# Filler matmuls ahead of TensorE's waits in the attention and recurrence stages

## The chip, the cores and the metric

The kernel runs on the 8 cores of one Trainium2 chip, one batch element a core, with no exchange between them. The time is that of the slowest core in device microseconds. The chip's two dies have four cores each.

## The reference

One decoder layer with two head groups side by side, then cross attention and a gated feed-forward part. What the change touches is the first half: sliding-window attention with sinks, and a chunked gated recurrence.

```python
h = rms_norm(x, norm_mix)
q_a, k_a, v_a, q_r, f_r, i_r, g_r = split(h @ w_in)
# A: 8 heads, 2 key/value heads of 64, window 128, partial rotary
scores = einsum('bnqhgd,bnkhd->bnhgqk', qb, kb) * 64 ** -0.5      # own block and the one before
probs  = softmax(concat([where(valid, scores, -inf), sink]))[..., :-1]
att    = rms_norm(einsum('bnhgqk,bnkhd->bnqhgd', probs, vb), att_out_gain)
# R: 4 heads of 128, chunks of 64 tokens
f = lb + (1 - lb) * sigmoid(f_logit); key = 1 - f; g = log(f); b = cumsum(g)
o = (q * exp(b)) @ state + scores(q, key, b) @ v
state = exp(b_last) * state + (key * exp(b_last - b)).T @ v
rec = rms_norm_head(o) * hg_out_gain * silu(g_r)
x = x + concat([att, rec]) @ w_out
x = x + cross_attention(rms_norm(x), rms_norm(mem))               # 256 memory tokens
x = x + (silu(gate) * up) @ w_down                                # hidden 2816
y = rms_norm(x, norm_final)
```

x has 2048 tokens of 1024 numbers a core. Matmuls are in bf16 with f32 sums.

## The kernel before

Activations lie transposed: 128 features on the partitions, tokens along the free side, in four groups (`g`) of 512 tokens. A weight unit is a [128, 1024] tile in a ring of eight slots that GpSimd's queue fills as slots are released. A projection (`proj_T`) is eight matmuls of 128x128 weights by 512 tokens into one PSUM bank.

The kernel is one straight list of instructions. `Ctx.op` records each one for its engine in the order in which it is called; it looks up which earlier instructions wrote or read the same tiles or banks (`_deps`), and puts a wait ahead of the instruction for each engine whose count has not been waited for yet (`_wait`, with `es.seen`). So each engine works off its own list in order, and a wait stops all that stands behind it. A recorded wait says only that the order has not been made sure of before; at run time it may long be fulfilled. `mm` is the helper that issues every matmul (L258 in the profile, while L262 is `act`, L266 `acopy`, L269 `vtt`, L279 `vstt`).

The attention stage goes over 16 blocks (`n`) of 128 queries. For each, `swa_front(n + 1)` makes four scores in banks 0 and 1 by turns (two for the first block), each followed by an exp on ScalarE and a mask on VectorE; `swa_tail_a(n)` takes four Ln and an Exp of the denominators in bank 5 and multiplies bank 4 by the result on VectorE; `swa_pv(n + 1)` multiplies the probabilities by V (bank 4) and by ones (bank 5), one half of the array's columns for each key head; `swa_tail_b(n)` squares, sums with ones (bank 6) and normalises. Between blocks stand pieces of the next group's projections: in the first block of a group the angle tables (VectorE, and a Sin on ScalarE) and two projections with rotation, in the second two more, in the third the keys and V, in the fourth nothing. A rotation is a copy of the projection on ScalarE, a matmul by a shuffle matrix (bank 3), two products and a sum on VectorE.

The recurrence stage takes 16 turns (4 heads by 4 groups). A turn is the part B of one (head, group) with the projections (part A) of the next between: `hgB_T` transposes the decayed keys (bank 7, bf16, `PST`), `hgA_F` projects the forget gate, followed by Tanh on ScalarE and a scan and a reciprocal on VectorE, `hgB_U` makes the eight state updates (banks 4 and 5), `hgB_A` the scores (bank 6), `hgA_Q` and `hgA_G` project, `hgB_REC` runs the eight chunk states in sequence on VectorE, each copied by ScalarE, `hgA_V` projects the values (bank 3), `hgB_O` makes the outputs (bank 6) and `hgB_N` squares, sums with ones (bank 4) and normalises.

The output projection, the cross attention and the feed-forward part follow.

Of the kernel before, what the change touches and what calls it, by code (L numbers as in the profile page):

```python
# [5 lines left out]
F32 = mybir.dt.float32  # L6
BF16 = mybir.dt.bfloat16
# [6 lines left out]
G = 512  # L14
# [3 lines left out]
EPS = 1e-6  # L18
NPRM = 64
THIRDS = [list(range(0, 8)), list(range(8, 15)), list(range(15, 22))]  # L20

U_XK = 0
U_XV = 8
# [10 lines left out]
def _ffn_units():  # L34
    lst = []
    for t, J in enumerate(THIRDS):
        for j in J:
# [11 lines left out]
def _unit_cols(u):  # L49
    if u >= U_FFN:  # L50
        kind, t, _ = FFN_UNITS[u - U_FFN]
        if kind == "down":
            return len(THIRDS[t]) * 128
    return 1024
# [12 lines left out]
class Ctx:  # L67
# [73 lines left out]
    def dma(self, queue, semname, out, in_, reads=(), writes=()):  # L141
# [9 lines left out]
        self._record(tok, reads, writes)  # L151
        return tok

    def alias(self, newkeys, oldkeys):
        toks = {}
        for k in oldkeys:
            st = self.keys.get(k)
            if st is None:
                continue
            cand = list(st[1].values())  # L160
            if st[0] is not None:
                cand.append(st[0])
            for t in cand:
                if t[0] not in toks or toks[t[0]][2] < t[2]:
                    toks[t[0]] = t
        for k in newkeys:
            st = self.keys.setdefault(k, [None, {}])
            for sid, t in toks.items():
                if sid not in st[1] or st[1][sid][2] < t[2]:
                    st[1][sid] = t  # L170
# [6 lines left out]
def build(dbg=None, stop=None):  # L177
    nc = bass.Bass("TRN2", target_bir_lowering=False)
    C = Ctx(nc)
# [13 lines left out]
    HT = nc.alloc_sbuf_tensor("HT", [128, 8, S], BF16)  # L193
# [5 lines left out]
    CB = nc.alloc_sbuf_tensor("CB", [128, 6, 128], BF16)  # L199
# [12 lines left out]
    S32 = nc.alloc_sbuf_tensor("S32", [128, 2, 128], F32)  # L212
    EBL = nc.alloc_sbuf_tensor("EBL", [128, 2, 8], F32)
    ES = nc.alloc_sbuf_tensor("ES", [128, 4], F32)
    PS = [nc.alloc_psum_tensor("PS%d" % i, [128, G], F32) for i in range(7)]
    PST = nc.alloc_psum_tensor("PST", [128, 2 * G], BF16)

    IDENT = CB[:, 0, :]
    ONES = CB[:, 1, :]
# [5 lines left out]
    def psk(i):  # L225
        return ("ps", i)

    def sfk(i):
        return ("sf", i)

    def sbk(i):
        return ("sb", i)
# [17 lines left out]
    def w_release(upto):  # L250
        if upto > WS.rel:
            WS.rel = upto
        w_pump()

    def mm(out, lhsT, rhs, start, stop, reads, writes, inc=None):
        if inc is None:
            inc = stop
        return C.op("pe", lambda e: e.matmul(out, lhsT=lhsT, rhs=rhs, start=start, stop=stop),  # L258
                    reads=reads, writes=writes, inc=inc)

    def act(out, in_, func, reads, writes, scale=1.0, bias=0.0):
        return C.op("act", lambda e: e.activation(out=out, in_=in_, func=func, scale=scale, bias=bias),  # L262
# [2 lines left out]
    def acopy(out, in_, reads, writes):  # L265
        return C.op("act", lambda e: e.copy(out=out, in_=in_), reads=reads, writes=writes)  # L266
# [27 lines left out]
    def tap(name, ap, shape, keys, dtype=F32):  # L294
        if name not in dbg:
            return
        d = nc.dram_tensor("dbg_" + name, list(shape), F32, kind="ExternalOutput").ap()
        dbg_out[name] = d
        C.dma("pool" if dtype != F32 else "sp", "dbg", d, ap, reads=keys)
# [5 lines left out]
    try:  # L305
# [8 lines left out]
        for g in range(NGRP):  # L314
            for h4 in range(2):
                C.dma("sp", "x%d" % g, X[:, 4 * h4:4 * h4 + 4, g * G:(g + 1) * G], xv[:, 4 * h4:4 * h4 + 4, g * G:(g + 1) * G],
                      writes=[("X", c, g) for c in range(4 * h4, 4 * h4 + 4)])
# [22 lines left out]
        hkey = lambda c, g: ("HT", c, g)  # L340
# [5 lines left out]
        for m in range(8):  # L346
            sl, sk = w_slot(U_XK + m)
# [6 lines left out]
        for hf in range(2):  # L354
            for tt in range(2):
                pb = 2 + tt
                for c in range(8):
                    sl, sk = w_slot(U_XV + hf * 4 + c // 2)
# [128 lines left out]
        def swa_pieces(g):  # L487
            bi = g % 2
            return [lambda: swa_tables(g, bi)] + [(lambda i=i: swa_proj(g, bi, i)) for i in range(5)] + [lambda: swa_v(g)]

        for f in swa_pieces(0):
            f()
        tap("qa0", QA[:, :, :], [128, 4, G], [qakey(0, i) for i in range(4)], BF16)
# [3 lines left out]
        for n in range(16):  # L497
            g, j = divmod(n, 4)
# [21 lines left out]
        I_KDT, I_AM, I_SQO = 8, 9, 10  # L520
# [41 lines left out]
        def hgA_V(x):  # L562
            g, t0 = x["g"], x["t0"]
            sl, sk = w_slot(x["ui"])
            for tt in range(4):
                for c in range(8):
                    mm(PS[3][:, tt * 128:(tt + 1) * 128], HT[:, c, t0 + tt * 128:t0 + (tt + 1) * 128],
                       sl[:, c * 128:(c + 1) * 128], c == 0, c == 7, [sk, hkey(c, g)], [psk(3)])
            acopy(x["vr"][:, :], PS[3][:, :], [psk(3)], [x["kv"]])

        hg_state = {"sidx": 0}
        KDT, AM, SQO = SB[I_KDT], SB[I_AM], SB[I_SQO]

        def hgB_T(x):
            if x["g"] == 0:
                C.op("dve", lambda e: e.memset(S32[:, 0, :], 0.0), writes=[("S32", 0)])
                hg_state["sidx"] = 0
            kd = x["kd"]
            for j in range(4):
                C.op("pe", lambda e, j=j: e.transpose(out=PST[:, j * 128:(j + 1) * 128], in_=kd[:, j * 128:(j + 1) * 128],  # L580
                                                     identity=IDENT), reads=[x["kkd"], "CB"], writes=[psk(7)])
            acopy(KDT[:, :], PST[:, 0:512], [psk(7)], [sbk(I_KDT)])

        def hgB_U(x):
            vr = x["vr"]
# [43 lines left out]
        def hgB_N(x):  # L629
            hd, g, bi, t0 = x["hd"], x["g"], x["bi"], x["t0"]  # L630
            act(SQO[:, :], PS[6][:, :], AF.Square, [psk(6)], [sbk(I_SQO)])
            mm(PS[4][:, :], ONES, SQO[:, :], True, True, [sbk(I_SQO), "CB"], [psk(4)])
            r = rsqrt_from(PS[4][:, :], psk(4), 7, G, 1.0 / 128)
            vtt(SF[7][:, :], PS[6][:, :], r, ALU.mult, [psk(6), sfk(7)], [sfk(7)])
            vstt(MIX[:, 4 + hd, t0:t0 + G], SF[7][:, :], PRM[:, 44 + hd:45 + hd], SGTb[bi][:, :], ALU.mult, ALU.mult,
                 [sfk(7), sfk(5 + bi), "PRM"], [mixkey(4 + hd, g)])

        C.op("dve", lambda e: e.memset(SF[8][:, :], 0.0), writes=[sfk(8)])
        its = [(hd, g) for hd in range(4) for g in range(NGRP)]
        xa = hg_ctx(its[0][0], its[0][1], 0)  # L640
        hgA_F(xa); hgA_Q(xa); hgA_G(xa); hgA_V(xa)
        for i, (hd, g) in enumerate(its):
            xb = hg_ctx(hd, g, i % 2)
            nxt = hg_ctx(its[i + 1][0], its[i + 1][1], (i + 1) % 2) if i + 1 < len(its) else None
            hgB_T(xb)
            if nxt: hgA_F(nxt)
            hgB_U(xb)
            hgB_A(xb)
            if nxt: hgA_Q(nxt)
            hgB_REC(xb)  # L650
            if nxt:
                hgA_G(nxt)
                hgA_V(nxt)
                if nxt["g"] == NGRP - 1:
                    w_release(U_HG + 4 * nxt["hd"] + 4)
            hgB_O(xb)
            hgB_N(xb)
        tap("mix", MIX[:, :, :], [128, 8, S], [mixkey(c, g) for c in range(8) for g in range(NGRP)], BF16)
        stage("mix")

# [23 lines left out]
        for h in range(4):  # L684
            for dc in range(2):
                u = U_XQ + 2 * h + dc
                sl, sk = w_slot(u)
# [5 lines left out]
            for g in range(NGRP):  # L693
                t0 = g * G
# [42 lines left out]
        u = U_FFN  # L737
        for t, J in enumerate(THIRDS):
            for jj, j in enumerate(J):
# [9 lines left out]
                w_release(u)  # L749
            if t < len(THIRDS) - 1:  # L750
                for m in range(8):
# [3 lines left out]
            else:  # L755
                for g in range(NGRP):
                    for m in range(8):
                        sl, sk = w_slot(u + m)
# [15 lines left out]
    for nm in ("out", "dbg"):  # L774
        if nm in C.dsem:
            d = C.dsem[nm]
# [140 lines left out]
```

How the kernel before makes its waits and increments, by code:

```python
    def _wait(self, es, need):  # L99
        for sid, (sem, val) in need.items():
            if sid.startswith("d_"):
                val = self.dsem[sid[2:]][1]
            if es.seen.get(sid, 0) >= val:
                continue
            if sid == es.name and es.name == "pe":
                continue
            if sid == es.name and es.pending and val > es.count:
                raise RuntimeError("wait on own pending instruction")
            es.eng.wait_ge(sem, val)
            es.seen[sid] = val
# [10 lines left out]
    def op(self, engname, fn, reads=(), writes=(), inc=True):  # L121
        inc = True
        psr = [k for k in reads if isinstance(k, tuple) and k[0] == "ps"]
        if psr:
            reads = [k for k in reads if k not in psr]
            writes = list(writes) + psr
        es = self.E[engname]
        self._wait(es, self._deps(reads, writes))
        ins = fn(es.eng)
        if inc:
            es.count += 1
            ins.then_inc(es.sem, 1)
            tok = (es.name, es.sem, es.count)
            es.pending = False
        else:
# [41 lines left out]
def build(dbg=None, stop=None):  # L177
# [589 lines left out]
                final_norm(NGRP - 1)  # L767
                u += 8
                w_release(u)
        assert u == NU
    except _Stop:
        pass
    for nm in ("out", "dbg"):
        if nm in C.dsem:
            d = C.dsem[nm]
            nc.sync.wait_ge(d[0], d[1])
    return nc, dbg_out
```

## Time and profile before

| | |
|---|---|
| time, median of 3 runs | 1451.82 us (1450.93 to 1451.97) |
| profiled execution | 1451.64 us, its span 1450.6 us on the slowest core |
| TensorE busy | 1089.7 us (75%) in 5186 matmuls |
| VectorE, ScalarE, GpSimd busy | 546.5 (38%), 498.8 (34%), 146.6 us (10%) |
| mean granted TensorE clock of the cores | 0.842 to 0.847 |
| attention stage | 95 to 368 us |
| recurrence stage | 368 to 676 us |
| the rest (output projection to the end) | 676 to 1451 us |

The profile counts a matmul as busy from its start to its modelled end, so the busy time of a row of matmuls has the tail of the last one in it; the pace is read from the starts or from a count over a long stretch. PEclk is the granted share of TensorE's clock: 1.00 is 2.4 GHz, 0.50 is 1.2 GHz, the only two levels; a number between is a mean over a stretch with both. In the timeline, several instructions of one form in a row are one line with a count, and the brackets hold the engine's idle time before the first of them and what ended it.

### The profile page before, as it was taken

What the parts mean: (1) busy time and instruction counts of PE and PEld (TensorE: products, weight loads), DVE (VectorE), ACT (ScalarE), POOL (GpSimd) and SP (SyncE); (2) the same over time, 40 slices, a digit from 0 to 9 for tenths busy, and PEclk for the clock granted to TensorE, in tenths of its full rate; (3) what the DMA queues carried; (4) which work ended last, traced back from release to release, by engine and by line L of the source; (5) the groups of instructions that cost most, each with busy time, mean ns of one, the idle gap of its engine ahead of it and who ended that gap; (6) DMA issues with size and microseconds to landing.
All of it is one profiled execution on the core that took longest, in us unless ns stands there. A gap on an engine that the chain in (4) does not pass through costs nothing.

```text
span 1450.6 us, 16323 instructions; the slowest of 8 cores (1447.8 to 1450.6 us)
## 1 busy us (share of the span) xinstructions
PE 1089.7 (75%) x5186; PEld 482.2 (33%) x5186; DVE 546.5 (38%) x904; ACT 498.8 (34%) x920; POOL 146.6 (10%) x199
## 2 busy tenths in 40 slices
PE   2645445454666666666969999799999999999965
PEld 0212122221333333333424334244444444444421
DVE  1074443443455444545452224532133213321344
ACT  2253443445355555553064540521100110011132
POOL 1200000000222232322000000000000000000000
PEclk9758766665777777777979999799999999999996
DMA  9900000010001010102201102112322313231114
GB/s 221 216 11 8 1 7 1 15 30 8 1 1 30 0 31 1 30 1 37 37 15 22 23 15 37 22 25 35 44 37 37 44 26 48 37 44 26 26 65 168
DMA packets 29266, 53.71 MB, mean 37 GB/s; under 512 B 2688, under 2 KB 5888, under 8 KB 29184
## 3 DMA queue, kind: packets, MB, share of 16 engines
q0 software_dynamic: 18864, 33.76, 15.4%
q1 hardware_dynamic: 10320, 18.91, 4.1%
q8 instruction: 45, 0.74, 0.2%
q14 instruction: 37, 0.30, 0.1%
HBM read 78.02 MB, written 8.39 MB: 60 GB/s over the span
## 4 chain that ended last, share of the span: by engine, by line
PE 60%; ACT 16%; DVE 10%; issue 9%; DMA 2%; DVEq 1%; ACTq 0%; SPq 0%; POOL 0%; POOLq 0%
PE PS L258 60%; ACT SF L262 7%; ACT SB L262 5%; DVE S L279 3%; ACT L262 2%; DVE SF L269 2%; DVE SF L541 1%; ACT SB L266 1%; DMA RING<-wu 1%; DVE SB L269 1%; DMA BIG<-memT 1%; DVE X L279 1%; DVE SF L283 1%; DVE BIG L279 1%; DVEq L109 1%
## 5 line engine op out<-in xcount | busy, mean ns | idle before, releaser
L258 PE MATMUL PS<-HT,RING 128*128 128x512 bf16 x2208 | 531.1, 403 | 3.2 <-DVE SF L269 3.2
L258 PEld LDWEIGHTS PS<-HT,RING 128*128 128x128 bf16 x2208 | 225.3, 103 | 284.8 <-issue 58.3
L258 PE MATMUL PS<-BIG,RING 128*128 128x512 bf16 (+1 forms) x1280 | 280.1, 381 | 13.7 <-DVE X L269 10.5
L262 ACT ACTIVATE SF<-PS 128x512 f32<-128x512 f32 (+2 forms) x201 | 114.2, 569 | 409.8 <-PE PS L258 409.4
L258 PE MATMUL PS<-SB,CB 128*128 128x512 bf16 (+3 forms) x330 | 123.0, 477 | 157.1 <-ACT SB L262 106.8
L269 DVE TENSOR_TENSOR BIG<-PS,SF 128x512 bf16<-128x512 f32 x120 | 81.5, 691 | 316.9 <-PE PS L258 316.9
L258 PEld LDWEIGHTS PS<-BIG,RING 128*128 128x128 bf16 x1280 | 127.3, 100 | 165.0 <-issue 23.9
L269 DVE TENSOR_TENSOR X<-PS,X 128x512 f32<-128x512 f32 x160 | 110.5, 691 | 151.2 <-PE PS L258 151.2
L149 POOL DMA_DIRECT2D RING<-wu x130 | 69.0, 535 | 956.9 <-PE PS L258 956.5
L262 ACT ACTIVATE SB<-X 128x512 bf16<-128x512 f32 x128 | 73.9, 620 | 176.2 <-PE PS L258 152.7
L258 PEld LDWEIGHTS PS<-SB,CB 128*128 128x128 bf16 (+1 forms) x330 | 36.3, 120 | 248.0 <-issue 243.9
L269 DVE TENSOR_TENSOR SF<-PS,SF 128x512 f32<-128x512 f32 x72 | 48.4, 690 | 153.4 <-ACT SF L262 116.9
L279 DVE SCALAR_TENSOR_TENSOR HT<-X,PRM,SF 128x512 bf16<-128x512 f32 x96 | 64.7, 746 | 70.6 <-ACT SF L262 70.6
L269 POOL TENSOR_TENSOR SB<-SF 128x512 bf16<-128x512 f32 x48 | 60.7, 1265 | 251.9 <-PE PS L258 207.3
L262 ACT ACT_TABLE_LOAD x42 | 53.9, 1283 | 53.9 <-PE PS L258 29.5
L266 ACT CAST SGB<-S 128x128 bf16<-128x128 f32 x128 | 38.0, 298 | 97.2 <-DVE S L279 97.2
L258 PE MATMUL PS<-SB,SWAX 128*64 128x512 bf16 x62 | 18.8, 619 | 67.9 <-DVE SF L269 64.9
L262 ACT ACTIVATE SB<-PS 128x512 bf16<-128x512 f32 x110 | 60.9, 597 | 12.3 <-PE PS L258 8.7
L258 PE MATMUL PS<-SB 64*128 64x128 bf16 (+1 forms) x256 | 31.4, 258 | 41.9 <-DVE SB L269 38.8
L286 DVE RECIPROCAL SF<-SF 128x512 f32<-128x512 f32 x16 | 53.6, 3353 | 1.7
L262 ACT ACTIVATE SF<-SF 128x512 f32<-128x512 f32 (+2 forms) x85 | 48.2, 567 | 13.1 <-DVE SF L269 5.7
L279 DVE SCALAR_TENSOR_TENSOR BIG<-SF,PRM 128x128 bf16<-128x128 f32 (+1 forms) x80 | 30.2, 428 | 58.7 <-ACT SF L262 56.6
(54 smaller groups left out, 547.6 us busy)
## 6 DMA issues: line engine op xcount, KB each, us to landing
RING<-wu POOLq DMA_DIRECT2D x114, 256.0 KB, 4.1
X<-xT SPq DMA_DIRECT2D x8, 1024.0 KB, 23.4
yT<-X SPq DMA_DIRECT2D x8, 1024.0 KB, 4.3
RING<-wu POOLq DMA_DIRECT2D x16, 224.0 KB, 3.9
BIG<-memT SPq DMA_DIRECT2D x8, 128.0 KB, 10.2
SF<-pos SPq DMA_DIRECT2D x4, 256.0 KB, 2.8
CB<-cst POOLq DMA_DIRECT2D x1, 192.0 KB, 5.8
PRM<-prm SPq DMA_DIRECT2D x1, 32.0 KB, 2.0
```

Of the source, the lines that this page charges most:

```text
L109: es.eng.wait_ge(sem, val)
L149: es.eng.dma_start(out=out, in_=in_).then_inc(d[0], 16)
L258: return C.op("pe", lambda e: e.matmul(out, lhsT=lhsT, rhs=rhs, start=start, stop=stop), reads=reads, writes=writes, inc=inc)
L262: return C.op("act", lambda e: e.activation(out=out, in_=in_, func=func, scale=scale, bias=bias), reads=reads, writes=writes)
L266: return C.op("act", lambda e: e.copy(out=out, in_=in_), reads=reads, writes=writes)
L269: return C.op(eng, lambda e: e.tensor_tensor(out=out, in0=in0, in1=in1, op=op), reads=reads, writes=writes)
L279: return C.op("dve", lambda e: e.scalar_tensor_tensor(out=out, in0=in0, scalar=scalar, in1=in1, op0=op0, op1=op1), reads=reads, writes=writes)
L283: return C.op(eng, lambda e: e.tensor_copy(out=out, in_=in_), reads=reads, writes=writes)
L286: return C.op("dve", lambda e: e.reciprocal(out=out, in_=in_), reads=reads, writes=writes)
L541: C.op("dve", lambda e: e.tensor_tensor_scan(out=SF[1][:, :], data0=SF[3][:, :], data1=SF[8][:, :], initial=1.0, op0=ALU.mult, op1=ALU.max ...
```

## The change

`mm` gets a fill. Where `FILL["n"]` is not 0, a matmul with `start` set is looked at by the new `would_wait`: would `_wait` put a wait ahead of it? If so, `FILL["n"]` matmuls of ones by the constants, 128x512, are issued first, into a bank that nothing reads. The number is 6 in the attention stage (bank 7), 4 in the recurrence stage (bank 3) and 0 elsewhere. For this the bf16 bank `PST` becomes an eighth f32 bank, the transposes of `hgB_T` become plain matmuls by the identity (so they go through `mm` too), the copy after them reads f32, and `hgA_V` writes bank 0 instead of bank 3. Matmuls without `start` get no fill.

```diff
+FILL_SWA = 6
+FILL_HG = 4
...
+    def would_wait(self, engname, reads, writes):
+        es = self.E[engname]
+        psr = [k for k in reads if isinstance(k, tuple) and k[0] == "ps"]
...
+        for sid, (sem, val) in self._deps(reads, writes).items():
+            if sid == es.name:
+                continue
+            if sid.startswith("d_"):
+                val = self.dsem[sid[2:]][1]
+            if es.seen.get(sid, 0) < val:
+                return True
+        return False
...
-    PS = [nc.alloc_psum_tensor("PS%d" % i, [128, G], F32) for i in range(7)]
-    PST = nc.alloc_psum_tensor("PST", [128, 2 * G], BF16)
+    PS = [nc.alloc_psum_tensor("PS%d" % i, [128, G], F32) for i in range(8)]
...
     def mm(out, lhsT, rhs, start, stop, reads, writes, inc=None):
-        if inc is None:
-            inc = stop
+        if FILL["n"] and start and C.would_wait("pe", reads, writes):
+            jb = FILL["bank"]
+            for _ in range(FILL["n"]):
+                C.op("pe", lambda e: e.matmul(PS[jb][:, :], lhsT=ONES, rhs=CBF[:, 0:G], start=True, stop=True),
+                     reads=["CB"], writes=[psk(jb)])
...
+        FILL["n"], FILL["bank"] = FILL_SWA, 7
         for f in swa_pieces(0):
...
-                    mm(PS[3][:, tt * 128:(tt + 1) * 128], HT[:, c, t0 + tt * 128:t0 + (tt + 1) * 128],
+                    mm(PS[0][:, tt * 128:(tt + 1) * 128], HT[:, c, t0 + tt * 128:t0 + (tt + 1) * 128],
...
-                C.op("pe", lambda e, j=j: e.transpose(out=PST[:, j * 128:(j + 1) * 128], in_=kd[:, j * 128:(j + 1) * 128],
-                                                     identity=IDENT), reads=[x["kkd"], "CB"], writes=[psk(7)])
-            acopy(KDT[:, :], PST[:, 0:512], [psk(7)], [sbk(I_KDT)])
+                mm(PS[7][:, j * 128:(j + 1) * 128], kd[:, j * 128:(j + 1) * 128], IDENT, True, True,
+                   [x["kkd"], "CB"], [psk(7)])
+            acopy(KDT[:, :], PS[7][:, :], [psk(7)], [sbk(I_KDT)])
...
+        FILL["n"], FILL["bank"] = FILL_HG, 3
         C.op("dve", lambda e: e.memset(SF[8][:, :], 0.0), writes=[sfk(8)])
...
             hgB_N(xb)
+        FILL["n"] = 0
```

This puts 714 fillers at 119 places into the attention stage and 492 at 123 places into the recurrence stage, 1206 in all; TensorE's 5186 matmuls become 6392, and the other engines' lists keep their length. In attention the fills stand ahead of projections (11), V (4), rotations (20), scores (36), value matmuls (17), denominators (15) and the norm (16). In the recurrence they stand ahead of the norm, the transposes, the output and V in each of the 16 turns, ahead of the first two state updates (31 in all) and the scores (15), and ahead of F, Q and G where these take new weights (13).

TensorE's list in attention, from the V projection (`RING,HT`) to the first value matmul (`PS4`), before:

```order
L258 MATMUL PS2<-RING,HT 128x128 [waits s_dve]
L258 MATMUL PS2<-RING,HT 128x128 x31
L258 MATMUL PS0<-QA2,SWAX 128x512
L258 MATMUL PS1<-QA2,SWAX 128x512 [waits s_dve]
L258 MATMUL PS0<-QA2,SWAX 128x512 [waits s_act]
L258 MATMUL PS1<-QA2,SWAX 128x512 [waits s_act]
L258 MATMUL PS4<-SB0,SWAX 64x512 [waits s_dve]
```

And now, from the fill ahead of that V projection (`PS7<-CB` is the fill, L278 its line):

```order
L278 MATMUL PS7<-CB 128x512 x6
L280 MATMUL PS2<-RING,HT 128x128 [waits s_dve]
L280 MATMUL PS2<-RING,HT 128x128 x31
L280 MATMUL PS0<-QA2,SWAX 128x512
L278 MATMUL PS7<-CB 128x512 x6
L280 MATMUL PS1<-QA2,SWAX 128x512 [waits s_dve]
L278 MATMUL PS7<-CB 128x512 x6
L280 MATMUL PS0<-QA2,SWAX 128x512 [waits s_act]
L278 MATMUL PS7<-CB 128x512 x6
L280 MATMUL PS1<-QA2,SWAX 128x512 [waits s_act]
L278 MATMUL PS7<-CB 128x512 x6
L280 MATMUL PS4<-SB0,SWAX 64x512 [waits s_dve]
```

A fill has come ahead of V, of the second to fourth score and of the value matmuls; the first score carries no wait and has none.

TensorE's list at the end of an attention block, the value matmuls (PS4), the denominators (PS5) and the norm (PS6), before:

```order
L258 MATMUL PS4<-SB0,SWAX 64x512 [waits s_dve]
L258 MATMUL PS4<-SB1,SWAX 64x512
L258 MATMUL PS5<-SB0,CB 64x512 [waits s_act]
L258 MATMUL PS5<-SB1,CB 64x512
L258 MATMUL PS4<-SB2,SWAX 64x512
L258 MATMUL PS4<-SB3,SWAX 64x512
L258 MATMUL PS5<-SB2,CB 64x512
L258 MATMUL PS5<-SB3,CB 64x512
L258 MATMUL PS6<-SB6,CB 128x128 [waits s_act]
```

The same end now:

```order
L278 MATMUL PS7<-CB 128x512 x6
L280 MATMUL PS4<-SB0,SWAX 64x512 [waits s_dve]
L280 MATMUL PS4<-SB1,SWAX 64x512
L278 MATMUL PS7<-CB 128x512 x6
L280 MATMUL PS5<-SB0,CB 64x512 [waits s_act]
L280 MATMUL PS5<-SB1,CB 64x512
L280 MATMUL PS4<-SB2,SWAX 64x512
L280 MATMUL PS4<-SB3,SWAX 64x512
L280 MATMUL PS5<-SB2,CB 64x512
L280 MATMUL PS5<-SB3,CB 64x512
L278 MATMUL PS7<-CB 128x512 x6
L280 MATMUL PS6<-SB6,CB 128x128 [waits s_act]
```

The denominators of the first key head are parted from its value matmuls by one fill, the norm from the denominators of the second by another.

TensorE's list in the recurrence, from the norm matmul of one turn (PS4 from SB10) over the transposes (PST) and F (PS0) to the first state updates (PS4, PS5), before:

```order
L258 MATMUL PS4<-SB10,CB 128x512 [waits s_act,s_dve]
L580 MATMUL PST<-CB,SB5 128x128 [waits s_pool]
L580 MATMUL PST<-CB,SB5 128x128 x3
L258 MATMUL PS0<-HT,RING 128x512 x8
L258 MATMUL PS4<-SB7,SB8 128x128 [waits s_act]
L258 MATMUL PS5<-SB7,SB8 128x128 [waits s_dve]
```

Now, where the transposes write PS7 and the fills PS3:

```order
L278 MATMUL PS3<-CB 128x512 x4
L280 MATMUL PS4<-SB10,CB 128x512 [waits s_act,s_dve]
L278 MATMUL PS3<-CB 128x512 x4
L280 MATMUL PS7<-CB,SB5 128x128 [waits s_pool]
L280 MATMUL PS7<-CB,SB5 128x128 x3
L280 MATMUL PS0<-HT,RING 128x512 x8
L278 MATMUL PS3<-CB 128x512 x4
L280 MATMUL PS4<-SB7,SB8 128x128 [waits s_act]
L278 MATMUL PS3<-CB 128x512 x4
L280 MATMUL PS5<-SB7,SB8 128x128 [waits s_dve]
```

There is a fill ahead of the norm, the transposes and each of the first two state updates, and none ahead of F.

## Rows read from the trace of the kernel before

**Rows 1.** Windows of two stages: start:end, length, busy us (count) by engine, PEclk, DMA.
```profile
95.07:368.33 273.26, 135.63 (x559) 53.80 (x558) 115.93 (x242) 114.15 (x230) 3.23 (x6) 0.67 0.05 9
368.33:675.84 307.51, 197.18 (x1358) 105.16 (x1357) 152.81 (x247) 170.25 (x318) 85.52 (x80) 0.77 0.08 15
```

**Rows 2.** Windows of dense matmuls, and of the end of an attention block.
```profile
1000.00:1100.00 100.00, 100.00 (x465) 45.35 (x464) 28.37 (x41) 10.15 (x17) 7.91 (x15) 1.00 0.28 40
301.04:304.47 3.43, 3.43 (x10) 1.06 (x8) 1.14 (x4) 0.59 (x2) 0.00 (x0) 0.55 0.00 0
272.90:275.30 2.40, 2.39 (x13) 1.41 (x14) 0.00 (x0) 0.59 (x1) 0.00 (x0) 0.50 0.00 0
```

**Rows 3.** Timeline, a block without projections: start, us, engine, line, form [idle before].
```profile
265.89 0.94 PE L258 MATMUL PS<-SWAX 64*128 64x512 bf16 x2
267.36 0.86 PE L258 MATMUL PS<-SWAX 64*128 64x512 bf16 x2 [0.53 <-ACT SB L262]
268.46 1.09 ACT L262 ACTIVATE SB<-PS 128x512 bf16<-128x512 f32 x2 [0.75 <-DVE SB L269]
272.07 0.69 DVE L269 TENSOR_TENSOR SF<-PS,SF 128x512 f32<-128x512 f32 x1 [1.94 <-ACT SF L262]
272.86 0.63 ACT L262 ACTIVATE SB<-SF 128x512 bf16<-128x512 f32 x1 [0.96 <-DVE SF L269]
272.91 1.19 PE L258 MATMUL PS<-SB,SWAX 128*64 128x512 bf16 x4 [4.69 <-DVE SF L269]
```

**Rows 4.** Timeline of TensorE, a block with two projections.
```profile
301.04 3.43 PE L258 MATMUL PS<-HT,RING 128*128 128x512 bf16 x8
305.30 0.38 PE L258 MATMUL PS<-SB,CB 128*128 128x512 bf16 x1 [0.82 <-ACT SB L266]
306.10 1.89 PE L258 MATMUL PS<-HT,RING 128*128 128x512 bf16 x8 [0.42 <-DVE SF L269]
308.91 0.38 PE L258 MATMUL PS<-SB,CB 128*128 128x512 bf16 x1 [0.93 <-ACT SB L266]
309.22 0.60 PE L258 MATMUL PS<-SWAX 64*128 64x512 bf16 x2
310.45 1.05 PE L258 MATMUL PS<-SWAX 64*128 64x512 bf16 x2 [0.62 <-ACT SB L262]
315.79 1.19 PE L258 MATMUL PS<-SB,SWAX 128*64 128x512 bf16 x4 [4.29 <-DVE SF L269]
```

**Rows 5.** Timeline of TensorE, the block with keys and V.
```profile
249.87 3.42 PE L258 MATMUL PS<-HT,RING 128*128 128x512 bf16 x8
263.37 1.19 PE L258 MATMUL PS<-SB,SWAX 128*64 128x512 bf16 x4 [4.33 <-DVE SF L269]
```

**Rows 6.** Timeline of TensorE, the block with the angle tables.
```profile
275.29 2.67 PE L258 MATMUL PS<-HT,RING 128*128 128x512 bf16 x8
285.06 0.58 PE L258 MATMUL PS<-SB,CB 128*128 128x512 bf16 x1 [7.10 <-ACT SB L266]
293.60 1.07 PE L258 MATMUL PS<-SWAX 64*128 64x512 bf16 x2 [1.69 <-ACT SB L262]
```

**Rows 7.** Timeline of TensorE and ScalarE, one turn of the recurrence stage.
```profile
420.44 0.58 PE L258 MATMUL PS<-SB,CB 128*128 128x512 bf16 x1 [1.89 <-ACT SB L262]
421.25 3.07 PE L258 MATMUL PS<-HT,RING 128*128 128x512 bf16 x8
424.40 1.28 ACT L262 ACT_TABLE_LOAD   x1 [0.21 <-PE PS L258]
433.08 0.22 PE L258 MATMUL PS<-SB 128*128 128x128 bf16 x1 [2.67 <-DVE SB L269]
438.88 0.59 PE L258 MATMUL PS<-SB,CB 128*128 128x512 bf16 x1 [1.89 <-ACT SB L262]
```

**Rows 8.** Windows in that stage: the output part, and the matmuls after it.
```profile
433.08:437.20 4.12, 1.97 (x12) 0.92 (x12) 2.54 (x8) 2.43 (x9) 3.98 (x5) 0.60 0.00 0
438.88:443.30 4.42, 4.42 (x15) 1.70 (x17) 0.94 (x2) 2.98 (x4) 0.00 (x0) 0.50 1.04 179
```

More of the change, by code:

```diff
@@ L152, in dma @@
         return tok
+    def would_wait(self, engname, reads, writes):
+        es = self.E[engname]
+        psr = [k for k in reads if isinstance(k, tuple) and k[0] == "ps"]
+        if psr:
+            reads = [k for k in reads if k not in psr]
+            writes = list(writes) + psr
+        for sid, (sem, val) in self._deps(reads, writes).items():
[6 more added lines that the diff above has]
+        return False
     def alias(self, newkeys, oldkeys):
@@ L253, in w_release @@
         w_pump()
+    FILL = {"n": 0, "bank": 7}
+    CBF = CB[:, :, :].rearrange("p a b -> p (a b)")
     def mm(out, lhsT, rhs, start, stop, reads, writes, inc=None):
-        if inc is None:
-            inc = stop
+        if FILL["n"] and start and C.would_wait("pe", reads, writes):
[3 more added lines that the diff above has]
+                     reads=["CB"], writes=[psk(jb)])
         return C.op("pe", lambda e: e.matmul(out, lhsT=lhsT, rhs=rhs, start=start, stop=stop),
-                    reads=reads, writes=writes, inc=inc)
+                    reads=reads, writes=writes)
     def act(out, in_, func, reads, writes, scale=1.0, bias=0.0):
@@ L566, in hgA_V @@
                 for c in range(8):
-                    mm(PS[3][:, tt * 128:(tt + 1) * 128], HT[:, c, t0 + tt * 128:t0 + (tt + 1) * 128],
-                       sl[:, c * 128:(c + 1) * 128], c == 0, c == 7, [sk, hkey(c, g)], [psk(3)])
-            acopy(x["vr"][:, :], PS[3][:, :], [psk(3)], [x["kv"]])
+                    mm(PS[0][:, tt * 128:(tt + 1) * 128], HT[:, c, t0 + tt * 128:t0 + (tt + 1) * 128],
+                       sl[:, c * 128:(c + 1) * 128], c == 0, c == 7, [sk, hkey(c, g)], [psk(0)])
+            acopy(x["vr"][:, :], PS[0][:, :], [psk(0)], [x["kv"]])
         hg_state = {"sidx": 0}
```

## The prediction

> **What bounds the kernel now.** I read the stretches of the stages first, with the granted clock: the attention stage has TensorE busy for half of its 273 us at a mean clock of 0.67, the recurrence stage for two thirds of 308 us at 0.77 [rows 1]. So in both TensorE mostly waits, and a large part of its own work goes at the lower of its two levels. The price of a 512-column matmul stands in the windows of dense work: 100 us hold 465 at a clock of 1.00, 0.215 us each (2.4 GHz); eight in 3.43 us, nearly all at half, give 0.43 us (1.2 GHz) [rows 2].
>
> Then the timeline of one attention block without a projection, a chain through three engines. Two scores at 265.89, two more at 267.36 (they wait until an exp has read their bank), the last two exps from 268.46 (the second at about 269.0), the four Ln, an Exp, the product at 272.07, the value matmuls at 272.91 after 4.69 us of idle, the norm, and the next group of matmuls at 275.29 [rows 3, 6]. TensorE's own part in it is the end: 2.4 us at a clock of 0.50 for the eight 64-column matmuls and the norm [rows 2]. Eight at 0.43 would take 3.4 us alone; in the trace they share it, as the two column halves run side by side.
>
> The recurrence repeats in 18.44 us, from one norm matmul (420.44) to the next (438.88). It is set by ScalarE and VectorE: before the recurrence matmuls TensorE idles 2.67 us, before the norm matmul 1.89 us, and ScalarE's table load for the next Tanh waits only 0.21 us for the F projection [rows 7].
>
> **The change, part by part.** It adds 1206 filler matmuls of 512 columns: 119 places times 6 in attention, 123 times 4 in the recurrence. Six cost 1.29 us at full clock and 2.57 at half; four cost 0.86 and 1.72. They stand ahead of each first matmul that carries a wait not yet seen when the program is recorded. This says nothing of whether anything is late when it runs, and TensorE cannot leave them once the awaited result is there. So each place costs what its fill exceeds the idle time, down to nothing where the idle time is longer.
>
> *Attention at full clock.* Pure block (five): the scores start at 0, the fills put the third at 1.72 and the fourth at 3.23; its exp can start at 3.7 (a matmul and about 0.25 us of handing over) where it started at 3.1: 0.6 us late. The fill ahead of the value matmuls is hidden (4.69 us). Behind them nothing hides: the denominators wait for a Ln that was read long before the product, and the norm for a Square that ends at 273.49, before the value part is through [rows 3]. Also the first fill parts the column halves, so two matmuls now run alone. 0.43 + 1.29 + 0.86 + 1.29 + 0.22 = 4.1 us where 2.4 stood: 1.7 more, though at twice the clock. Together +2.3, five times: 11.5 us.
>
> Block with two projections (three): from 301.04 the rotation matmul stood at 4.3, the second projection at 5.1, the second rotation at 7.9, the scores at 8.2 and the value matmuls at 14.75 [rows 4]. With a projection at 1.72 (it took 3.43) and four fills these become 3.0, 4.5, 7.5 and 7.75; then the fourth score at 11.0, its exp at 11.45, and 3.9 us later (269.0 to 272.91 in rows 3) the value matmuls at 15.35: 0.6 late. With the end, +2.3, three times: 7.
>
> Block with the key projection and V (three): 13.5 us from 249.87 to the value matmuls [rows 5]. Now 3.0, V at 4.5, the first score at 6.2, then three fills, as the second score waits for the new keys: fourth score at 10.8, value matmuls at 15.2. With the end +3.4, three times: 10.
>
> Block with the angle tables (three): the first rotation idles 7.10 us, its fill is hidden [rows 6]. TensorE then starts at half: rotation and fill take 3.0 us where 0.8 stood, the projection about 2.6 instead of 3.57; 1.7 late at the scores, 0.75 for the fourth score (the third has 1.69 us to hide its fill), 1.7 at the end: +4.2, three times: 12.6.
>
> First group, before and in the first block: five turns of projection and rotation at 4.5 us instead of the 3.6 between 305.30 and 308.9 [rows 4], three fills in the first scores and values with nothing to hide them, the end: about 12. Sum at full clock: **53 us slower**.
>
> *What the clock adds.* Of the 4.69 us before the values some 2.9 to 3.2 stay idle. [...] If it never falls, this costs 0; if the whole end runs at half in all 16 blocks, 4.1 us each, 66 us. Each fall costs half of its 3.4 us, 1.7; I take 13 of them: **22 us**, nearer to the lower end, since the fills after the gap are the dense work that brings it back.
>
> *Recurrence.* Seven fills in most turns (ahead of the norm, transpose, two of the state updates, the scores, V and the output). The one before the norm hides in 1.89 us, that before the output in 2.67 us. At full clock the norm, a fill, the transpose and F end at 3.0; the table load could not start before 3.75 anyway (3.96 less its wait of 0.21), so F stops being late: 0.2 us gained, up to 0.7 where F ran wholly at half. At half they end at 6.0: 2.3 us late. The row of the output part shows that sparse matmuls lower the clock without long idleness (1.97 us busy of 4.12, clock 0.60), and that it was still 0.50 in the next 4.42 us, fully busy [rows 8]. So it falls in most turns still; the fill before the norm brings it back earlier, the fill before the transpose spends that. Per turn between -0.55 and +2.3; I take +0.3, 15 times: 4.5 us. Fills for weight slots in three turns 2.6; the first turn and the last, which has no next projections to stand behind, 4. Together **+11**. The transposes become plain matmuls of the same shape and the copy reads f32 instead of bf16: both between -0.1 and +0.1 us a turn, beside the table load, taken as 0. V moves to bank 0, whose Tanh and copy are long done: 0. The output projection then starts warm: -2.
>
> 1451.64 us, the profiled execution's own time (1.0 above its span, 0.2 below the median of the runs), + 53 + 22 + 11 - 2 = **1536 us**.
>
> **Rivals.**
> 1. *The clock holds.* With the gaps cut, full clock through both stages: no 22, the recurrence at -0.55 for 15 turns with 6 for its edges, so -2: 1451.6 + 53 - 2 - 2 = 1501. For it: the longest gap drops from 4.69 to about 3 us. Against it: the sparse output part in rows 8. The Trainium skill, TensorE: Matmul & The Clock Gate, section "Why this matters for your kernels", advises against idle gaps between bursts of matmuls so that the clock stays at full; by that this rival would be the result. The trace agrees that it falls after gaps, and shows besides that a stretch of small, spaced matmuls does not hold it.
> 2. *The fills run at half.* Each gap leaves the clock low for the whole end of a block and the first score fills: the 66 us instead of 22, another 1.2 us in each of 16 blocks (two score fills at 2.57, partly hidden), the recurrence at +2: 1451.6 + 53 + 66 + 19 + 36 - 2 = 1624. For it: a pure block's end is at 0.50 now. Against: fills are dense work.
> 3. *Faster.* The fills cost nothing, as ScalarE and not TensorE ends each block, and only the clock counts: the ends of 16 blocks 1.3 us shorter, ten projections 1.7, the recurrence 8, the start of the next stage 2: 48 us, 1404 us; it decides where less than half of the 53 + 48 us of exposed fill is really on the chain, from where the total falls below before. Against it: the norm's and the denominators' fills stand between the product and the next Ln in a row that has no idle time.
> 4. *It does nothing*: the fills are issued and hidden, and the clock is as before: 1452. The same exposed fills speak against it.
>
> **How the numbers follow.** Forecast (1510 to 1572) 0.55; rival 1 (1480 to 1510) 0.17; rival 2 (above 1572) 0.21; rival 3 0.05; rival 4 0.02. The range leaves out rivals 3 and 4 and the far part of rival 2: 1488 to 1600. By the bounds of 0.2%, about what a measurement of this kernel tells from no change: faster 0.05, same 0.02, slower 0.93.
>
> **What would show it.** Attention stage about 348 us instead of 273 and recurrence about 318 instead of 308; the time after both unchanged. A pure block of some 12 us at full clock, TensorE without idle time except some 3 us before the value matmuls; fills in the end of the block with nothing else running. PEclk in attention above 0.67, some 0.8 to 0.9. Wrong, if attention's blocks keep 9.4 us (the fills are hidden), if the clock in attention stays below 0.7 (rival 2), if the recurrence's turns move by more than 2 us, or if the stages after it change.

## The result, and the profile after

| | before | after |
|---|---|---|
| time, median | 1451.94 us (10 runs) | 1532.67 us (9 runs, 1531.76 to 1544.81) |
| ratio, 95% interval | | 1.0566 [1.0546, 1.0587] |
| profiled execution, its span | 1451.64, 1450.6 us | 1533.54, 1532.5 us |
| start of the attention stage | 95.1 us | 93.2 us |
| attention stage | 273.3 us, clock 0.67 | 355.7 us, clock 0.91 |
| recurrence stage | 307.5 us, clock 0.77 | 309.0 us, clock 0.96 |
| the rest | 774.8 us | 774.6 us |

The kernel became 81 us slower, and all of it is in the attention stage: -1.9 + 82.5 + 1.5 - 0.2 = 81.9 us between the two spans. The medians here and below are those of all runs (e7's is a single run), and the ratios leave out a few runs in which one die had a lower clock.

The page of the kernel after, its span, TensorE's busy time, the clock in 40 slices, the chain of waits and the group of the fills:

```profile
span 1532.5 us, 18751 instructions; the slowest of 8 cores (1528.4 to 1532.5 us)
...
PE 1308.8 (85%) x6392; PEld 571.1 (37%) x6392; DVE 549.1 (36%) x904; ACT 503.4 (33%) x920; POOL 146.6 (10%) x199
...
PEclk9669898999989999999897999969999999999996
...
PE 72%; ACT 12%; DVE 7%; issue 5%; DMA 2%; DVEq 0%; SPq 0%; ACTq 0%; POOL 0%; POOLq 0%
PE PS L280 58%; PE PS L278 14%; ACT SF L284 5%; ACT SB L284 4%; DVE S L301 2%; DMA RING<-wu 1%; DVE SF L291 1%; DMA BIG<-memT 1%; ACT L284 1%; DVE X L301 1%; DVE SB L291 1%; ACT SB L288 1%; DVE SF L305 0%; ACT SGB L288 0%; DVEq L111 0%
...
L278 PE MATMUL PS<-CB 128*128 128x512 bf16 x1206 | 321.8, 400 | 0.0
```

TensorE is busier by ten points of the span and the kernel slower. The line to read is the chain: L278, the fills, holds 14% of 1532.5 us, some 215 us of the way to the end. Work that was to stand in idle time has become the path. The share is not the loss, though: followed stage by stage, the fills hold 39.8% of the chain in attention, 142 us, and 22.3% in the recurrence, 69 us, and that stage became only 1.5 us longer. That group shows 0.0 us of idle time ahead of it: a fill never waits, it only makes others wait.

Windows of the three stages, which answer to [rows 1] (columns as there):

```profile
93.21:448.93 355.72, 280.44 (x1273) 109.67 (x1272) 117.46 (x242) 116.40 (x230) 3.17 (x6) 0.91 0.04 7
448.93:757.94 309.01, 271.68 (x1850) 138.32 (x1849) 153.76 (x247) 172.39 (x318) 85.52 (x80) 0.96 0.08 15
757.94:1532.50 774.56, 712.94 (x3137) 308.37 (x3135) 257.80 (x378) 180.99 (x308) 44.36 (x84) 0.95 0.23 39
```

So the clock did rise, in both stages. In attention TensorE's busy time doubled with it, and the stage is 30% longer; VectorE and ScalarE do the same work there as before (117 and 116 us).

One block without projections at full clock, TensorE with the ScalarE and VectorE rows on its chain; it answers to [rows 3]:

```profile
228.62 0.60 PE L280 MATMUL PS<-QA,SWAX 64*128 64x512 bf16 x2
229.15 1.47 PE L278 MATMUL PS<-CB 128*128 128x512 bf16 x6
230.55 0.09 PEld L280 LDWEIGHTS PS<-QA,SWAX 64*128 64x128 bf16 x1 [0.42 <-issue]
230.55 0.39 PE L280 MATMUL PS<-QA,SWAX 64*128 64x512 bf16 x1
230.87 1.47 PE L278 MATMUL PS<-CB 128*128 128x512 bf16 x6
232.27 0.39 PE L280 MATMUL PS<-QA,SWAX 64*128 64x512 bf16 x1
232.59 1.47 PE L278 MATMUL PS<-CB 128*128 128x512 bf16 x6
232.76 0.60 ACT L284 ACTIVATE SB<-PS 128x512 bf16<-128x512 f32 x1 [0.97 <-PE PS L280]
235.90 0.69 DVE L291 TENSOR_TENSOR SF<-PS,SF 128x512 f32<-128x512 f32 x1 [1.94 <-ACT SF L284]
236.73 0.59 PE L280 MATMUL PS<-SB,SWAX 128*64 128x512 bf16 x2 [2.67 <-DVE SF L291]
237.26 1.47 PE L278 MATMUL PS<-CB 128*128 128x512 bf16 x6
238.66 0.40 PE L280 MATMUL PS<-SB,CB 128*64 128x512 bf16 x1
...
239.65 1.47 PE L278 MATMUL PS<-CB 128*128 128x512 bf16 x6
240.74 0.42 PEld L280 LDWEIGHTS PS<-SB,CB 128*128 128x128 bf16 x4
240.95 0.39 PE L280 MATMUL PS<-SB,CB 128*128 128x128 bf16 x4
241.18 1.67 PE L280 MATMUL PS<-HT,RING 128*128 128x512 bf16 x7
```

From scores to the next group it takes 12.56 us, where 9.40 stood (265.89 to 275.29 in rows 3 and 6). Two things lengthen it. The last exp now waits for TensorE (0.97 us idle, put down to the score), so the value matmuls stand 8.11 us behind the scores instead of 7.02. And from the value matmuls on nothing is idle: 4.45 us to the next group instead of 2.38, two fills of 1.40 and 1.30 us among them. Only the fill at 232.59 is free: 2.67 us of idle time are left behind it.

### The profile page after: what moved, and what is told of

It is laid out like the page before. It is cut to its first block, busy times and chain, and to the rows that moved or that the text cites. A ratio compares the mean times of both kernels' runs of the same rounds, so it can differ in the third digit from the quotient of the medians.

```text
span 1532.5 us, 18751 instructions; the slowest of 8 cores (1528.4 to 1532.5 us)
## 1 busy us (share of the span) xinstructions
PE 1308.8 (85%) x6392; PEld 571.1 (37%) x6392; DVE 549.1 (36%) x904; ACT 503.4 (33%) x920; POOL 146.6 (10%) x199
## 4 chain that ended last, share of the span: by engine, by line
PE 72%; ACT 12%; DVE 7%; issue 5%; DMA 2%; DVEq 0%; SPq 0%; ACTq 0%; POOL 0%; POOLq 0%
PE PS L280 58%; PE PS L278 14%; ACT SF L284 5%; ACT SB L284 4%; DVE S L301 2%; DMA RING<-wu 1%; DVE SF L291 1%; DMA BIG<-memT 1%; ACT L284 1%; DVE X L301 1%; DVE SB L291 1%; ACT SB L288 1%; DVE SF L305 0%; ACT SGB L288 0%; DVEq L111 0%
## 5 line engine op out<-in xcount | busy, mean ns | idle before, releaser
L280 PE MATMUL PS<-HT,RING 128*128 128x512 bf16 x2208 | 496.7, 384 | 0.0
L278 PE MATMUL PS<-CB 128*128 128x512 bf16 x1206 | 321.8, 400 | 0.0
L280 PEld LDWEIGHTS PS<-HT,RING 128*128 128x128 bf16 x2208 | 217.5, 99 | 261.6 <-issue 15.7
L280 PE MATMUL PS<-SB,CB 128*128 128x512 bf16 (+3 forms) x330 | 118.3, 418 | 122.8 <-ACT SB L284 90.2
L278 PEld LDWEIGHTS PS<-CB 128*128 128x128 bf16 x1206 | 110.8, 101 | 147.2 <-issue 50.6
L280 PEld LDWEIGHTS PS<-SB,CB 128*128 128x128 bf16 (+1 forms) x330 | 31.6, 104 | 213.6 <-issue 204.3
L280 PE MATMUL PS<-SB,SWAX 128*64 128x512 bf16 x62 | 22.3, 444 | 41.5 <-DVE SF L291 40.2
```

The costliest lines, as they stand in the source:

```text
L278: C.op("pe", lambda e: e.matmul(PS[jb][:, :], lhsT=ONES, rhs=CBF[:, 0:G], start=True, stop=True), reads=["CB"], writes=[psk(jb)])
```

## The experiments

Eleven runs with the kernel after among them. For each: the edit against the kernel after, the expectation on record, the measurement.

| run | what is filled | median us | ratio to before, 95% interval |
|---|---|---|---|
| after | both stages | 1532.67 | 1.0566 [1.0546, 1.0587] |
| e1 | nothing | 1452.05 | 0.9997 [0.9988, 1.0007] |
| e2 | attention | 1533.06 | 1.0558 [1.0541, 1.0575] |
| e3 | recurrence | 1459.06 | 1.0045 [1.0032, 1.0058] |
| e4 | both, not the block ends | 1496.61 | 1.0303 [1.0286, 1.0319] |
| e5 | both, attention 12 a place | 1648.74 | 1.1345 [1.1325, 1.1365] |
| e6 | attention, long gaps alone | 1438.78 | 0.9905 [0.9886, 0.9924] |
| e7 | both, not the denominators | 1507.26 (one run) | |
| e8 | recurrence, 8 ahead of the norm | 1448.52 | 0.9967 [0.9956, 0.9978] |
| e9 | e6 and e8 together | 1431.19 | 0.9855 [0.9837, 0.9874] |
| e10 | e9, longest gaps filled up | 1429.52 | 0.9833 [0.9818, 0.9848] |

**e1, banks and transposes alone.** No fills, the rest of the change stays.

```diff
-FILL_SWA = 6
-FILL_HG = 4
+FILL_SWA = 0
+FILL_HG = 0
```

> The change without any fill: transposes as plain matmuls into an f32 bank, V in bank 0. Theory (only exposed fills cost): 1452 us within 2, both stages as long as before (273 and 308 us). Rival (the moved banks or the plain matmuls cost): slower by 5 to 15 us, all of it in the recurrence stage, about 0.3 to 1 us a turn.

1452.05 us; attention 274 us at a clock of 0.66, recurrence 307.5 us at 0.77, as before. The moved banks, the transposes as plain matmuls and the f32 copies cost nothing that can be measured: the 0 of the sum holds. (`mm` also loses its `inc` argument; `Ctx.op` sets it to True in both kernels.)

**e2 and e3, the fills of one stage alone.** `FILL_HG = 0` in e2, `FILL_SWA = 0` in e3.

> Fills in attention alone. Theory (the loss is attention's): 1531 us within 4, attention 356 us and recurrence 308 us. Rival (the two stages share the loss, as the 11 us forecast for the recurrence had it): about 1522 us.

> Fills in the recurrence alone. Theory (gain of 0.7 us in turns at full clock, given back at the edges and where the clock falls): 1453 us within 3. Rival 1, the forecast's +11 us: 1463 us. Rival 2, the clock holds in all turns: 1443 us.

e2 measured 1533.06 us, e3 1459.06. Windows of e2, its attention and its recurrence stage:

```profile
92.24:447.03 354.79, 279.14 (x1273) 109.29 (x1272) 117.46 (x242) 116.18 (x230) 3.17 (x6) 0.91 0.04 7
447.03:754.23 307.20, 196.74 (x1358) 105.03 (x1357) 152.78 (x247) 170.42 (x318) 85.53 (x80) 0.76 0.09 15
```

The whole loss stands in attention with the recurrence as it was before. e3 fell between my figure and its rival. Its attention stage is that of before and its recurrence takes 311.1 to 313.1 us by core, against 309.0 of after: the same fills, but the clock falls seven times in the stage instead of five, four turns with a fall instead of three take 20.5 to 21.0 us where most others take 18.04, and the time to the first norm is 34.96 us instead of 33.81. What the fills of this stage cost is so not one number: +1.5 us behind a filled attention stage, +4 to +6 behind an unfilled one.

**e4, no fill at a block's end.** Theory: the fills ahead of the denominators and of the norm are the dearest, as nothing is idle there.

```diff
-        if FILL["n"] and start and C.would_wait("pe", reads, writes):
+        if FILL["n"] and start and not (FILL["bank"] == 7 and writes[0] in (psk(5), psk(6))) and C.would_wait("pe", reads, writes):
```

> As changed, but no fill ahead of the denominators and of the norm in attention (31 places of 119). Theory (time is that of the exposed fills): 15 x (1.4 + 0.5 for the parted column halves) + 16 x 1.35 = 50 us less, 1483 us, and up to 15 more if the clock now falls oftener: 1483 to 1498. Rival (these fills pay for themselves by holding the clock): 1520 us or more.

1496.61 us, inside the theory's range, near its upper end: the two kinds of place, 31 of 119, hold 36 of the 81 us. The clock falls more often without them (13 to 18 times by core, 11 to 13 in after) and stands at 0.86 to 0.90 in the stage. They do keep the clock up, at more than it gives back.

**e5, twelve instead of six a place in attention** (`FILL_SWA = 12`).

> As changed, with 12 instead of 6 fillers at each place in attention. Theory (each exposed place pays its streaming time at full clock, a place with idle time left pays nothing): about 95 of 119 places are exposed, 95 x 1.29 = 123 us more, less up to 20 because the clock falls less often: 1635 to 1655. Rival 1 (every fill is paid, hidden or not): 119 x 1.29 = 154 us, 1686. Rival 2 (fills run at half): 95 x 2.57 = 244 us, 1777.

1648.74 us. Its attention window:

```profile
93.57:558.71 465.14, 420.09 (x1988) 176.61 (x1986) 117.45 (x242) 116.04 (x230) 3.16 (x6) 0.97 0.03 6
```

Six more a place cost 109.4 us in the stage (the stages after it are another 3 to 5 us longer), although the clock rises from 0.91 to 0.97 and falls four or five times only. At 1.29 us a place that is as if 85 of the 119 places paid in full. The better clock, bought with exposed work, was not worth it.

**e6, only in the long gaps.** Sixteen fills, ahead of the value matmuls and of each group's first rotation, none anywhere else and none in the recurrence. It asks whether fills lose as such or lose by their place.

```diff
-FILL_SWA = 6
-FILL_HG = 4
+FILL_SWA = 16
+FILL_HG = 0
...
-        if FILL["n"] and start and C.would_wait("pe", reads, writes):
+        if FILL["n"] and start and (writes[0] == psk(4) or FILL.get("rot")) and C.would_wait("pe", reads, writes):
...
+            FILL["rot"] = i == 0
             mm(PS[3][:, :], PSW, SB[7][:, :], True, True, [sbk(7), "CB"], [psk(3)])
+            FILL["rot"] = False
```

> Fills only where TensorE idles long: 16 ahead of the value matmuls (4.7 us idle) and of the first rotation of each group (7 us), none elsewhere and none in the recurrence. Theory (hidden fills are free and hold the clock for the end of the block and the projections): about -1.1 us in five pure blocks, -2.8 in six with projections, -1.6 in three with tables, +3 in the first: -24 us, 1428. Rival (the clock falls all the same; 16 at half are 6.9 us and stick out of the gap by 2.2 us at 16 places): 1452 + 35 = 1487.

1438.78 us, faster than before: the right way, but 13 to 15 us where I had 24. Timeline of TensorE in e6, the end of a block without projections and the block with the tables:

```profile
199.61 3.63 PE L278 MATMUL PS<-CB 128*128 128x512 bf16 x16
204.37 0.75 PE L280 MATMUL PS<-SB,SWAX 128*64 128x512 bf16 x4 [1.13 <-DVE SF L291]
204.79 1.08 PE L280 MATMUL PS<-SB,CB 128*64 128x512 bf16 x8
205.71 1.89 PE L280 MATMUL PS<-HT,RING 128*128 128x512 bf16 x8
207.44 3.62 PE L278 MATMUL PS<-CB 128*128 128x512 bf16 x16
215.44 0.59 PE L280 MATMUL PS<-SB,CB 128*128 128x512 bf16 x1 [4.38 <-ACT SB L288]
216.23 3.57 PE L280 MATMUL PS<-HT,RING 128*128 128x512 bf16 x8 [0.21 <-DVE SF L291]
...
224.98 5.25 PE L278 MATMUL PS<-CB 128*128 128x512 bf16 x16
```

Where the fill fits its gap (1.13 us left over) the end runs at full clock, 1.34 us from the values to the next group instead of 2.38, and such a block takes 8.46 us against 9.54. But after the tables' gap 4.38 us stayed idle, the clock fell, the projection took 3.57 us, and the next 16 fills ran in part at half and used up more than their gap: that block takes 25.5 to 26.1 us as before (24.9 to 25.8).

**e7, no fill at the denominators alone** (the condition of e4 with `psk(5)` only).

> As changed, but no fill ahead of the denominators (15 places). Theory (that fill costs its own 1.4 us and about 0.5 because it parts the two column halves that ran side by side): at full clock the end of a block, value matmuls to the next group, takes 2.55 us instead of 4.45. Rival (only the fill's own time): 3.05 to 3.15 us. Time 1505 to 1515.

1507.26 us, as expected. In the timeline of TensorE the value matmuls and the denominators now follow each other; this is a block whose end runs at full clock:

```profile
309.59 0.75 PE L280 MATMUL PS<-SB,SWAX 128*64 128x512 bf16 x4 [2.66 <-DVE SF L291]
310.02 0.75 PE L280 MATMUL PS<-SB,CB 128*64 128x512 bf16 x4
310.70 1.47 PE L278 MATMUL PS<-CB 128*128 128x512 bf16 x6
...
312.23 1.89 PE L280 MATMUL PS<-HT,RING 128*128 128x512 bf16 x8
```

The end, values to the next group, takes 2.64 us (309.59 to 312.23): near the theory's 2.55, and not the rival's 3.05 or more. Eight 64-column matmuls take 1.11 us (309.59 to 310.70). With the fill between them the same eight take 0.53 and 0.99 us around it (236.73 to 237.26 and 238.66 to 239.65 above): parting the halves costs 0.41 us a block beside the fill.

**e8, the recurrence with the fill sized to its gap.** Eight instead of four ahead of the norm, none in the last turn, none in attention.

```diff
-FILL_SWA = 6
+FILL_SWA = 0
...
+    I_SQO_ = 10
...
-            for _ in range(FILL["n"]):
+            for _ in range(8 if sbk(I_SQO_) in reads and jb == 3 else FILL["n"]):
...
+            if not nxt:
+                FILL["n"] = 0
             hgB_T(xb)
```

> Fills in the recurrence alone, 8 instead of 4 ahead of the norm (1.05 us idle are left there at full clock) and none in the last turn. Theory (the 1.05 us of idle time ahead of the norm let the clock fall in some turns, at 2 to 2.5 us each): stage 303 us, 1449. Rival (it falls because of the sparse output part; 8 at half then stick out by 1.5 us in each such turn): stage 313 or more, 1459 or more.

1448.52 us; the stage 302.4 us at a clock of 0.97, with two falls. TensorE in e8 from the start of an output part to the norm (its lines are one further down, L279 is the fill), and a window over the turns between the first and the last:

```profile
471.83 0.22 PE L281 MATMUL PS<-SB 128*128 128x128 bf16 x1
...
474.30 1.89 PE L279 MATMUL PS<-CB 128*128 128x512 bf16 x8
476.37 0.38 PE L281 MATMUL PS<-SB,CB 128*128 128x512 bf16 x1 [0.19 <-ACT SB L285]
```

```profile
403.00:656.00 253.00, 236.66 (x1660) 122.31 (x1659) 133.34 (x210) 150.43 (x274) 73.23 (x68) 1.00 0.08 14
```

Eight leave 0.19 us of idle time, four left 1.05 (below): still hidden, and the falls are two, against five in after and seven in e3, which like e8 fills nothing in attention; against e3 the stage is 9 to 11 us shorter. Both falls lie at the stage's edges. In between the clock stays at 1.00, although the output part is as sparse as in after (2.47 us, 471.83 to 474.30), so the rival is false. Turns at full clock take 18.05 us in after and here alike; against after, three turns without their fall give 5.6 us and the unfilled last turn 2.2 (10.74 against 12.95), while the first turn takes 1.1 more.

**e9 and e10, both together.** e9 is e6 and e8 in one kernel. e10 puts 32 fills ahead of each group's first rotation and none into the first block's values; its edit is shown against e9.

```diff
-            for _ in range(8 if jb == 3 and sbk(10) in reads else FILL["n"]):
+            for _ in range(8 if jb == 3 and sbk(10) in reads else 32 if FILL.get("rot") else FILL["n"]):
...
+        FILL["n"] = 0
         swa_pv(0, *fr)
+        FILL["n"] = FILL_SWA
```

> Dense matmuls only in gaps, both stages: 16 ahead of the value matmuls and of each group's first rotation in attention, and in the recurrence 4 per place and 8 ahead of the norm, none in its last turn. If what a fill is worth is decided at its own place, the two gains add: attention 256-260 us, recurrence 302-303, the rest 776, together 1438.8 - 5.1 = about 1433.5 us (1431 to 1437). If the gain of one stage is given back in the next (weights fetched later, a stage that starts on a busier queue), it stays at 1438 or more.

> As the run with both, but 32 dense matmuls ahead of each group's first rotation (the 16 left 4.38 us idle after them and the clock fell there), and none at the first block's values (8.54 us from its scores to the next scores with them, 4.34 without). My theory, that the shortfall of the gap-only run was the clock falling at the tables: the second projection then runs at full (3.5 to 1.9 us, four times, -6), the 16 at the third scores' values fit their gap (7.1 to about 5 us, three times, -6), the first block gives -4: about 1433.5 - 16 = 1417 us (1411 to 1425), granted clock of the attention stage .95 or more. Rival, that 32 stick out of the gap or the clock falls all the same: 1429 or more.

e9 measured 1431.19 us: the two gains add. e10 has 1429.52 us (1425.44 in its best run, some 1427 by its ratio), not the 1417 I expected. The timeline of TensorE in e10, at the tables:

```profile
206.60 7.07 PE L278 MATMUL PS<-CB 128*128 128x512 bf16 x32
214.60 0.38 PE L280 MATMUL PS<-SB,CB 128*128 128x512 bf16 x1 [0.93 <-ACT SB L288]
215.40 1.89 PE L280 MATMUL PS<-HT,RING 128*128 128x512 bf16 x8 [0.42 <-DVE SF L291]
...
221.03 1.07 PE L280 MATMUL PS<-QA,SWAX 64*128 64x512 bf16 x2 [1.90 <-ACT SB L284]
222.43 5.81 PE L278 MATMUL PS<-CB 128*128 128x512 bf16 x15 [0.34 <-issue]
```

The first half of the theory holds: 32 fit the gap, and the projection behind them runs at full clock (1.89 us, 3.57 in e6). The second half fails: the clock falls a little later, by the third score (1.07 us for two, 0.60 at full), and the fills at the values run at half in most of 5.81 us. The attention stage is 250 to 256 us by core where e9 has 256 to 259; the intervals of the two kernels' times overlap. Fewer fills at that one place were not tried.

## Why the prediction was right

The forecast was 1536 us, and 1532.67 came out, by the mechanism named: no place can be left early, so each costs what its fill exceeds the idle time. Its signs are there (355.7 us for 348 in attention at a clock of 0.91, 12.56 us for about 12, 2.67 us idle for about 3, the rest unchanged), all but the recurrence, which took 309.0 us and not 318; and e4, e5 and e6 bear the mechanism out from three sides. That the sum came within 4 us is in good part luck: the steps were 17 us too small, the clock 9 and the recurrence 9.5 too large, and these errors cancel.

*The full-clock steps: 53 forecast, about 70 measured.* The norm-to-norm times of the blocks, less 1.6 us for each block whose values met a fall, give: blocks without projections 15 (11.5 forecast), two projections 10 (7), keys and V 15 (10), tables 14 (12.6), the first group and its block 15 (12). (The "four fills" of a block with two projections are three, in the forecast's own sum and in the trace.) The common cause is the price of a place. I had 1.29 us of streaming for six fills and 0.215 for the matmul behind; the trace has 1.40 from a fill's start to the matmul behind it (229.15 to 230.55) and 0.32 from that to the next fill (230.87). The weights of the matmul behind a fill are loaded only as it starts (both at 230.55); those of the norm are loaded 0.21 us ahead (240.74), and there the fill takes 1.30. That the load is the cause is read from these rows; no run tests it. So the fourth score came at 3.65 us, not 3.23, and the end took 4.45, not 4.1. In a block without projections the difference is 3.16 - 2.3 = 0.86 us for its four exposed places, about 0.2 each, and over the 85 places that e5 shows as paid in full it makes some 17 to 18 us, the missing 17.

*The clock: 22 forecast, about 13 measured.* Thirteen falls stand in the stage after (11 to 13 by core), as many as I took, but only eight of them in the values' gaps; the three at the tables and the one in the first group were in my steps already, and one lies at the stage's last edge. Eight at 1.6 us make 13. One such end, TensorE in after:

```profile
409.02 0.59 PE L280 MATMUL PS<-SB,SWAX 128*64 128x512 bf16 x2 [2.67 <-DVE SF L291]
409.54 2.45 PE L278 MATMUL PS<-CB 128*128 128x512 bf16 x6
...
413.57 1.47 PE L278 MATMUL PS<-CB 128*128 128x512 bf16 x6
```

The idle time is the same 2.67 us as in the block at full clock above; the fill behind it takes 2.45 us, the next one 1.47 again. Blocks with such an end take 14.11 to 14.29 us from norm to norm, those without 12.65: a fall costs some 1.6 us, near the 1.7 of the forecast, and what was off is the count. No run shows the 3.4 us at half, of which that 1.7 is the half: the 3.43 us at 301.04 in [rows 4] are one projection inside a longer row of matmuls, which begins at 298.66 with the block's end.

*The recurrence: +11 forecast, +1.5 measured.* The step that failed is "so it falls in most turns still". It falls five times in the 16 turns, before in each. The turns came out near the forecast's bounds, 18.05 us at full clock and 20.5 to 20.8 with a fall, 2.5 or more above that; I had weighed the two wrongly. I had also taken a turn of before at 18.44 us, one of the shorter ones: they take 18.35 to 19.34, 18.8 on average, so full clock gives back 0.7 a turn. What changed stands in the output part of a turn and the norm behind it, which answer to [rows 7] and [rows 8]:

```profile
516.77:519.24 2.47, 1.25 (x13) 0.72 (x12) 1.74 (x5) 1.41 (x5) 2.33 (x4) 1.00 0.00 0
519.24:523.00 3.76, 2.71 (x16) 1.23 (x17) 0.00 (x0) 3.00 (x5) 1.48 (x3) 1.00 0.47 66
```

```profile
515.90 1.03 PE L278 MATMUL PS<-CB 128*128 128x512 bf16 x4
...
519.24 1.02 PE L278 MATMUL PS<-CB 128*128 128x512 bf16 x4
521.32 0.38 PE L280 MATMUL PS<-SB,CB 128*128 128x512 bf16 x1 [1.05 <-ACT SB L284]
```

The fills ahead of V and of the output push the start of the output part back, while ScalarE and VectorE go on preparing its inputs. So it takes 2.47 us instead of 4.12, with dense work right before it and behind it, and the clock stays at 1.00. I had read the sparse stretch of before as a fixed property of the stage; its length was the wait for the other engines, and that is what a fill ahead of it takes up. Nor does its row show that sparse matmuls lower the clock by themselves. The same part of before, in two windows on either side of the clock's fall:

```profile
433.08:433.86 0.78, 0.38 (x4) 0.23 (x4) 0.50 (x3) 0.43 (x2) 0.78 (x2) 1.00 0.00 0
433.87:437.20 3.33, 1.58 (x10) 0.69 (x8) 2.03 (x6) 1.99 (x8) 3.19 (x4) 0.50 0.00 0
```

The clock fell 0.8 us into the output part, behind the 2.67 us of idle time ahead of it. The fills of after take up this idle time and shorten the part at once, and no run parts the two. e8 shows only that a part of 2.47 us keeps the clock when the idle time behind it is 0.19 us as well.

*The output projection's warm start: -2 forecast, -0.2 measured* (774.8 to 774.6 us); the clock fell once more in the last turn, at 754.6 us, and so the projection still starts at half.

*The rivals.* Rival 1, the clock holds (1501), nearly came true in the recurrence and not in attention. Rival 3 (1404, the fills hidden) is false for this kernel for the reason given, but e9 shows its core: hidden fills make the kernel 20 us faster. Rivals 2 and 4 (1624 and 1452) are ruled out by the time, and rival 2 by the 1.47 us that most fills take too. The range of 1488 to 1600 left out the lowest 8 us of rival 1 too, which the forecast doesn't say.

## What to carry to other kernels

Work added to keep the clock up has to be placed by the idle time that the trace shows at that very place, and sized below it; a recorded wait is no idle time. Where the fill is longer and TensorE is on the chain, as in attention, the chain pays the excess, and at each place about 0.2 us more, and the clock never gave that back here (+5.6% with fills at every wait of attention, -1.0% with fills in its long gaps alone). Where other engines set the pace, as in the recurrence, fills at every wait cost little and sizing one to its gap made them a gain (+0.5% in e3, -0.3% in e8; -1.5% to -1.7% with both stages). A fill ahead of a sparse stretch can shorten the stretch itself, so count the falls of the clock in the new trace and don't carry them over from the old one.

## What the runs showed of the hardware

- Dense matmuls with a result that nobody reads raise the granted clock like real work: from 0.67 to 0.97 as the mean over attention in e5, from 0.77 to 0.97 over the recurrence in e8, with the other engines' work unchanged.
- The same program stretch at the same idle time can keep or lose the clock: two blocks with 2.67 us of idle time, one at 1.47 us for the fill behind it, one at 2.45. What decides between them these runs don't settle.
- Matmuls on the two column halves share time: eight of 512 columns took 1.11 us in e7, where eight at 0.215 us would take 1.72. A full-width fill between them cost 0.41 us a block beside its own length.
- All eight cores ran TensorE at a mean clock of 0.97 through a stage (e5, e8), and the rest took 776 us there at 0.94 to 0.95, where it took 775 at 0.95 before. The two levels are not quite all: two cores of e8 stood at 0.81 for 4.7 us of the rest.
